# Two VectorE steps moved at the border of gate and down units, and the last tail sums moved between the layers, in a two-layer fp32 decoder step

## The chip, the cores and the metric

One core of one Trainium2 chip runs the whole step. The metric is the device time of one launch in microseconds, the median of a few runs; a profiled execution of the same program gives the span and the trace.

## The reference

```python
def _swiglu(x, w_gate, w_up, w_down):
    return (jax.nn.silu(x @ w_gate) * (x @ w_up)) @ w_down

def _layer(x, ...):
    x = _layer_norm(ALPHA * x + 0.5 * _swiglu(x, ffn1_w_gate, ffn1_w_up, ffn1_w_down), ln1_g, ln1_b)
    h = x @ w_in                      # pooling, window attention, cross attention, three gates
...
    x = _layer_norm(ALPHA * x + merged @ w_o, ln2_g, ln2_b)
    x = _layer_norm(ALPHA * x + 0.5 * _swiglu(x, ffn2_w_gate, ffn2_w_up, ffn2_w_down), ln3_g, ln3_b)
    return x, new_k, new_v, new_pool
```

There are 576 rows of x (512 of a prompt and 64 of a sample group), a model width of 1024, a hidden width of 2816 and two layers, so four feed-forward networks (FFNs). The change touches the FFNs and the normalisation between the two layers.

## The kernel before

**Arithmetic.** Activations lie transposed, 128 features on the partitions and two halves of 288 rows along the free axis. Each fp32 factor is split into a rounded part "hi" and a rest "lo", and each product of 128x128 weights with 128x288 activations takes three matmuls (hi by hi, hi by lo, lo by hi). The two halves of rows and the pairs of feature blocks form 2x2 block products, which the FFNs compute in Winograd's form of Strassen's scheme: a unit has seven products P1 to P7 in place of eight, and sums of weight blocks and of activation blocks feed them.

**Units.** An FFN is a list of units, `SEQ`: 22 gate-and-up units (G) and three parts of four down units (D). A part's D units come after the G units 0 to 6, 7 to 12 and 13 to 18, so each FFN has three borders G to D and three borders D to G, and the kernel has twelve of each. A G unit has 12 matmuls in a product (four pairs of blocks), a D unit 9. The first three G units (the head) and the last two hidden blocks (the tail) are computed without Strassen's scheme.

**TensorE (PE)** takes the products in the order of `RUN`. Between two units u and u+1 that order is P7 of u, P1 of u+1, P4 of u, P3 of u, and then P5, P6, P2 and P7 of u+1. P1, P6, P7 and P4 use one PSUM bank, `al`; P5 and P3 use `de`; P2 adds to `ep`. Since several products accumulate into a bank, PE has to wait until the other engines have read it: P3 of a G unit waits for the semaphore `de_read`, which VectorE's `sum_c22` (L1334) raises. In a D unit P7 waits for the first and P4 for the second increment of `al_dve`; VectorE's `onto_x` raises both, once after P6 and once after P7. `onto_x` adds the bank to x: by L1314 in a network's first part, and by a pipeline drain and L1317 in the other two.

**Weights.** SyncE loads a unit's raw weights. Their sums are VectorE's, in PSUM: `first_sums` (L1178, two sums at once), `second_sum` (L1183) and `third_sum` (L1188). Before `first_sums`, ScalarE copies one block into PSUM (`fill_a21`, L756). ScalarE rounds each product's weights to hi (`fill`, L719), one after another in the order P6, P7, a copy of P1's result (L811), P2, P1 of the next unit, P4, P3; VectorE (for sums, `rest_of_sum`, L1169) and GpSimd (for raw blocks) take the rests. Each engine works through its program in order, as `ffn` writes it for iteration u.

**Between the layers.** After the last unit PE computes the tail in eight products for each half of rows, and VectorE adds them to x in four steps for each half (`tail_onto_x`, L1402). `norm_head(0, 2)` on VectorE then normalises half 0 by blocks c = 0 to 7 (`scale`, L1426, and after it the rest of the block before, `rest_of_x`, L1484), with the tail sums of half 1 strewn in. PE starts the next network's head on the blocks of half 0 as they come (`head`); it may write the second bank of that head only after the last tail sum. Into the head's matmuls PE puts the `mean` of half 1 (ten matmuls on a matrix of ones) and later its `variance`; after the mean VectorE centers half 1 (`center`, L1415), ScalarE squares it, and after the variance VectorE scales it for PE's second half.

Of the kernel before, what the change touches and what calls it, by code (L numbers as in the profile page):

```python
# [13 lines left out]
D = 1024  # L14
KC = D // P
# [49 lines left out]
SEQ = []  # L65
# [111 lines left out]
def build(nc, wblk, wg, wd, wt_d, x0, mem0, cst_d, par_d, mks_d, mvs_d, kcs_d, vcs_d, sps_d,  # L177
          y_out, kT_out, v_out, poolp_out, pools_out, mk_out, mv_out, kc_out, vc_out):
    with ExitStack() as ctx:
# [979 lines left out]
        def _(dve):  # L1159
# [97 lines left out]
            def rest_of_hidden(fb, n, group):  # L1257
                forms = slice(*H_GROUPS[n][group])
                dve.wait_ge(h_hi, h_count(fb, n, group))
                nc.vector.tensor_tensor(htl[:, n % 3, forms, :], hf[:, forms, :],  # L1260
                                        hth[:, n % 3, forms, :].bitcast(F32), ALU.subtract).then_inc(h_lo, 1)
# [46 lines left out]
            def ffn(fb):  # L1308

                def onto_x(u, m, h, bank, first):  # L1310

                    xm = x[:, 2 * SEQ[u][2] + m, half(h)]
                    if first and SEQ[u][1] == 0:
                        return nc.vector.scalar_tensor_tensor(out=xm, in0=xm, scalar=ALPHA, in1=bank,  # L1314
                                                              op0=ALU.mult, op1=ALU.add)
                    dve.drain()
                    return nc.vector.tensor_tensor(xm, xm, bank, ALU.add)  # L1317

                for u in range(HEADS, FU + 1):
                    on, more = u < FU, u + 1 < FU  # L1320
                    g_old = HEADS < u and SEQ[u - 1][0] == "G"
                    d_old = HEADS < u and not g_old
                    d = on and SEQ[u][0] == "D"
                    j_old = SEQ[u - 1][1]
                    groups = H_GROUPS[j_old // 2] if g_old else []
                    r, r_old = u % 2, (u - 1) % 2

                    def sum_c22(unit):

                        dve.wait_ge(al_act, 2 * g_count(fb, unit))  # L1330
                        if unit == FU - 1:
                            dve.wait_ge(f_done, done(fb, unit, "P5"))
                        dve.drain()
                        nc.vector.tensor_tensor(c22[:, :], u3[:, :], de[unit % 2], ALU.add).then_inc(de_read, 1)  # L1334

                    if g_old and u > HEADS + 1:
                        sum_c22(u - 1)
                    if d_old:
                        dve.wait_ge(f_done, done(fb, u - 1, "P7"))
                        onto_x(u - 1, 1, 1, al[r_old], True).then_inc(al_dve, 1)  # L1340
                        onto_x(u - 1, 1, 1, de[r_old], False).then_inc(de_read, 1)
                    if on and u > HEADS:
                        rest_of_sum(fb, u, "P6")
                        third_sum(fb, u)
                        rest_of_sum(fb, u, "P7")
                    if u > HEADS + 1 and put_off(u - 2):
                        j = SEQ[u - 2][1]
                        rest_of_hidden(fb, j // 2, len(H_GROUPS[j // 2]) - 1 if j % 2 else 0)
                    if g_old:
                        dve.wait_ge(f_done, done(fb, u - 1, "P4"))  # L1350
                        dve.wait_ge(c11_silu, g_count(fb, u - 1))
                        nc.vector.scalar_tensor_tensor(out=hf[:, h_place(j_old, 0), :], in0=c11[:, :], scalar=0.5, in1=al[r_old],
                                                       op0=ALU.mult, op1=ALU.mult).then_inc(al_free, 1)
                        if not on:
                            dve.drain().then_inc(h_ready, 1)
                            rest_of_hidden(fb, j_old // 2, 1)
                        dve.wait_ge(f_done, done(fb, u - 1, "P3"))
                        nc.vector.tensor_tensor(c12[:, :], u2[:, :], de[r_old], ALU.add).then_inc(de_free, 1)
                    if d_old:
                        dve.wait_ge(f_done, done(fb, u - 1, "P4"))  # L1360
                        onto_x(u - 1, 1, 0, al[r_old], True).then_inc(al_free, 1)
                        dve.wait_ge(f_done, done(fb, u - 1, "P3"))
                        onto_x(u - 1, 0, 1, de[r_old], False).then_inc(de_free, 1)
                    if on and u > HEADS:
                        rest_of_sum(fb, u, "P3")
                    if g_old:
                        dve.wait_ge(c12_silu, g_count(fb, u - 1))
                        nc.vector.scalar_tensor_tensor(out=hf[:, h_place(j_old, 1), :], in0=c12[:, :], scalar=0.5,
                                                       in1=c22[:, :], op0=ALU.mult, op1=ALU.mult)
                    if more:  # L1370
                        first_sums(fb, u + 1)
                    if u == HEADS:
                        sum_c22(u)
                    if d:
                        dve.wait_ge(f_done, done(fb, u, "P6"))
                        onto_x(u, 0, 1, al[r], True).then_inc(al_dve, 1)
                    if g_old:
                        hidden_sums(fb, j_old)
                        if (j_old % 2 or j_old not in PARTED) and not put_off(u - 1):
                            rest_of_hidden(fb, j_old // 2, len(groups) - 1 if j_old % 2 else 0)  # L1380
                    elif d_old and SEQ[u - 1][2] == 3:
                        rest_of_hidden(fb, SEQ[u - 2 - SEQ[u - 1][2]][1] // 2, 0)
                    if more:
                        rest_of_sum(fb, u + 1, "P5")
                        second_sum(fb, u + 1)
                    if u == HEADS:
                        rest_of_hidden(fb, 1, 0)
                    if d:
                        dve.wait_ge(f_done, done(fb, u, "P2"))
                        onto_x(u, 0, 0, ep, True).then_inc(ep_free, 1)  # L1390
                for w in range(KC // 2):
                    tail_onto_x(fb, w, 0)
                    if w > 0:
                        tail_into_mean(w)
                    if fb % 2 == 0 and 0 < w < 3:
                        rest_w(pq(fb // 2, Q_IN), w - 1)

            def tail_onto_x(fb, w, h):

                dve.wait_ge(f_done, done(fb, "T", 2 * w + 1, h))  # L1400
                xw = x[:, 2 * w:2 * w + 2, half(h)]
                nc.vector.tensor_tensor(xw, xw, halves(pair[w % 2]), ALU.add).then_inc(tail_add, 1)  # L1402
# [61 lines left out]
            def norm_head(l, n):  # L1464
# [36 lines left out]
                for c in range(KC):  # L1501
                    scale(n, 0, c)
                    if c > 0:
                        rest_of_x(0, c - 1)
                    if n == 1 and c in (2, 5):
                        residual(2 + c // 5, 1)
                    if n == 2 and c in (1, 4):
                        tail_onto_x(fb - 1, 1 + c // 4, 1)
                rest_of_x(0, KC - 1)
                if n == 2:  # L1510
                    tail_onto_x(fb - 1, 3, 1)
                else:
                    residual(6, 1)
                    residual(7, 1)
                center(l, n, 1)
# [345 lines left out]
        def _(pe):  # L1861
# [165 lines left out]
            def head(fb):  # L2027
# [26 lines left out]
                def block(g, w, h):  # L2054
                    begin_block(g, w, h)
                    for c in range(KC):
                        chunk(g, w, h, c)
                        if fb and (g, w, h, c) == ((1, 0, 0, 1) if n == 1 else (1, 0, 0, 7)):
                            variance(l, n, 1)

                for h in range(2):

                    lag = (4, 2)[h]
                    for c in range(KC + lag):
                        if c < KC:
                            if c == 0:
                                begin_block(0, 0, h)
                            pe.wait_ge(xf_lo, x_count(fb, h, c))
                            chunk(0, 0, h, c)
                        if c >= lag:  # L2070
                            if c == lag:
                                begin_block(0, 1, h)
                            chunk(0, 1, h, c - lag)
                        if fb and (h, c) == (0, 4 if n == 1 else KC + 1):
                            mean(l, n, 1)
                    block(1, 0, h)
                    block(1, 1, h)
# [410 lines left out]
```

## Time and profile before

| | us |
|---|---|
| median of 3 runs | 2363.19 (2363.01 to 2365.28) |
| the profiled execution's own time | 2364.38 |
| its span (first to last instruction) | 2362.6 |
| PE busy | 2329.5 (99% of the span) |
| DVE (VectorE) busy | 1628.8 (69%) |
| ACT (ScalarE) busy | 1218.0 (52%) |
| POOL (GpSimd) busy | 646.5 (27%) |

Times in the rows are microseconds from the span's start. PE starts a matmul before the one ahead of it has ended, so matmuls of 0.29 us follow each other at steps of 0.13 us. Idle time is counted from the end of the last matmul, and the views name a wait only where that is over 0.15 us. The time that PE loses by a wait is therefore about 0.16 us more than the idle time shown.

### The profile page before, as it was taken

To read this page: it belongs to the slowest core of one execution; us is meant where nothing else is said; L and a number is where in the kernel's file an instruction comes from. 1 tells how busy PE (TensorE), PEld (TensorE's weight loads), DVE (VectorE), ACT (ScalarE), POOL (GpSimd) and SP (SyncE) were. 2 spreads that over 40 slices of the span, in tenths; PEclk is the share of its full clock that TensorE was granted. 3 is DMA by queue.
4 is the path that set the end of the run, shared out by engine and by line. 5 is a ranking of instruction groups with operands and counts; after the bars stand their busy time and mean duration, and the time that the engine had idled before them with its cause. 6 is when DMAs were issued, how large, how long until landed. Compare 5 with 4: busy or idle time off the path is not lost.

```text
span 2362.6 us, 44967 instructions
## 1 busy us (share of the span) xinstructions
PE 2329.5 (99%) x17537; PEld 2281.7 (97%) x17537; DVE 1628.8 (69%) x2722; ACT 1218.0 (52%) x2478; POOL 646.5 (27%) x573
## 2 busy tenths in 40 slices
PE   8999999999999999999999999999999999999998
PEld 8999999999999999999999999999999999999997
DVE  4878786755445787878578787766544458877775
ACT  5655555455323565555565556554552236665654
POOL 1334334230000233333423333342200021333333
PEclk9999999999999999999999999999999999999999
DMA  6222224222222122232213322333122231222221
GB/s 239 93 104 87 94 94 158 69 91 60 72 82 97 72 81 99 90 108 90 90 54 110 108 90 87 111 128 107 56 66 76 86 116 49 89 97 92 98 99 58
DMA packets 54482, 221.29 MB, mean 94 GB/s; under 512 B 15904, under 2 KB 18848, under 8 KB 41184
## 3 DMA queue, kind: packets, MB, share of 16 engines
q1 hardware_dynamic: 54272, 218.41, 27.0%
q8 instruction: 141, 2.31, 0.4%
q14 instruction: 69, 0.57, 0.1%
HBM read 213.58 MB, written 6.04 MB: 93 GB/s over the span
## 4 chain that ended last, share of the span: by engine, by line
PE 89%; DVE 7%; ACT 2%; DVEq 1%; issue 1%; DMA 0%; POOL 0%; ACTq 0%; SPq 0%; POOLq 0%
PE pair L2022 14%; PE pair L2024 14%; PE pair L2023 14%; PE pair L1865 10%; PE pair L1869 10%; PE pair L1867 10%; PE S L2022 2%; PE S L2024 2%; PE S L2023 2%; PE TP L1869 1%; PE TP L1867 1%; PE TP L1865 1%; PE TP L2203 1%; DVE htl L1260 1%; PE TP L2182 1%; PE S L1976 1%
## 5 line engine op out<-in xcount | busy, mean ns | idle before, releaser
L2023 PE MATMUL pair<-xtl,hiA 128*128 128x288 f32 x1216 | 358.8, 295 | 0.0
L2024 PE MATMUL pair<-xth,loA 128*128 128x288 f32 x1216 | 358.4, 295 | 0.0
L2022 PE MATMUL pair<-xth,hiA 128*128 128x288 f32 x1216 | 358.3, 295 | 0.0
L1766 POOL TENSOR_TENSOR loB<-rawB,hiB 128x512 fp32r<-128x512 f32 (+1 forms) x128 | 174.6, 1365 | 448.9 <-ACT hiB L719 448.9
L719 ACT ACTIVATE hiA<-TP 128x512 fp32r<-128x512 f32 (+1 forms) x372 | 194.0, 556 | 150.0 <-DVE TP L1183 72.2
L1169 DVE TENSOR_TENSOR loA<-TP,hiA 128x512 fp32r<-128x512 f32 (+1 forms) x372 | 236.3, 635 | 16.4 <-ACT hiA L719 13.2
L1766 POOL TENSOR_TENSOR loB<-rawA,hiB 128x512 fp32r<-128x512 f32 (+1 forms) x120 | 152.4, 1270 | 342.0 <-ACT hiB L719 342.0
L2024 PEld LDWEIGHTS pair<-xth,loA 128*128 128x128 f32 x1216 | 228.7, 188 | 0.0
L2023 PEld LDWEIGHTS pair<-xtl,hiA 128*128 128x128 f32 x1216 | 228.3, 188 | 0.0
L2022 PEld LDWEIGHTS pair<-xth,hiA 128*128 128x128 f32 x1216 | 228.0, 187 | 0.0
L1164 DVE TENSOR_TENSOR loA<-rawA,hiA 128x1024 fp32r<-128x1024 f32 x92 | 114.1, 1242 | 161.3 <-ACT hiA L706 160.8
L1865 PE MATMUL pair<-xh,hiA 128*128 128x288 f32 x960 | 211.5, 302 | 0.0
L1869 PE MATMUL pair<-xh,loA 128*128 128x288 f32 x960 | 205.4, 296 | 0.0
L1867 PE MATMUL pair<-xl,hiA 128*128 128x288 f32 x960 | 205.3, 295 | 0.0
L2022 PE MATMUL pair<-xth,hiB 128*128 128x288 f32 x608 | 180.6, 297 | 3.6 <-DVE c L1334 3.6
L2023 PE MATMUL pair<-xtl,hiB 128*128 128x288 f32 x608 | 179.4, 295 | 0.0
L2024 PE MATMUL pair<-xth,loB 128*128 128x288 f32 x608 | 178.8, 294 | 0.0
L2022 PE MATMUL pair<-hth,hiA 128*128 128x288 f32 x576 | 172.2, 299 | 1.6 <-DVE x L1317 1.6
L2024 PE MATMUL pair<-hth,loA 128*128 128x288 f32 x576 | 169.5, 294 | 0.0
L2023 PE MATMUL pair<-htl,hiA 128*128 128x288 f32 x576 | 169.4, 294 | 0.0
L1865 PEld LDWEIGHTS pair<-xh,hiA 128*128 128x128 f32 x960 | 153.6, 189 | 8.0 <-issue 7.0
L1782 POOL TENSOR_TENSOR wl_head<-rawA,wh_head 128x512 fp32r<-128x512 f32 x4 | 5.5, 1366 | 553.1 <-ACT wh_head L740 553.1
(400 smaller groups left out, 7012.4 us busy)
## 6 DMA issues: line engine op xcount, KB each, us to landing
rawA<-in_wblk SPq DMA_DIRECT2D x104, 512.0 KB, 3.4
rawA<-in_wg SPq DMA_DIRECT2D x44, 1024.0 KB, 4.8
rawB<-in_wg SPq DMA_DIRECT2D x44, 1024.0 KB, 4.8
rawB<-in_wd SPq DMA_DIRECT2D x24, 768.0 KB, 4.1
rawA<-in_wd SPq DMA_DIRECT2D x24, 768.0 KB, 4.4
rawA<-in_wt_d SPq DMA_DIRECT2D x4, 1024.0 KB, 4.8
rawB<-in_wt_d SPq DMA_DIRECT2D x4, 1024.0 KB, 4.9
mcs<-in_mks SPq DMA_DIRECT2D x2, 2048.0 KB, 11.3
```

The lines of the kernel that those rows point to most:

```text
L719: nc.scalar.activation(slot((hiA, hiB), prod, n), src, ACT.Copy).then_inc(f_hi, 1)
L1164: nc.vector.tensor_tensor(lo, raw_of(qq)[0][:, s, :], hi.bitcast(F32), ALU.subtract).then_inc(w_lo, 1)
L1169: nc.vector.tensor_tensor(slot((loA, loB), prod, n), sum_bank(prod, n), slot((hiA, hiB), prod, n).bitcast(F32), ALU.subtract).then_inc(f_l ...
L1260: nc.vector.tensor_tensor(htl[:, n % 3, forms, :], hf[:, forms, :], hth[:, n % 3, forms, :].bitcast(F32), ALU.subtract).then_inc(h_lo, 1)
L1766: nc.gpsimd.tensor_tensor(slot((loA, loB), prod, n), quarter(u, prod, n), slot((hiA, hiB), prod, n).bitcast(F32), ALU.subtract).then_inc(f ...
L1865: nc.tensor.matmul(out(h), wt[0], xt[0](h), start=(kk == 0), stop=False)
L1867: nc.tensor.matmul(out(h), wt[0], xt[1](h), start=False, stop=False)
L1869: last = nc.tensor.matmul(out(h), wt[1], xt[0](h), start=False, stop=(kk == nk - 1))
L1976: nc.tensor.matmul(S[:, h, 0:TH], ones, squares(c), start=(c == 0), stop=False)
L2022: nc.tensor.matmul(bank, wt_hi, xt[0], start=start, stop=False, skip_group_check=True)
L2023: nc.tensor.matmul(bank, wt_hi, xt[1], start=False, stop=False, skip_group_check=True)
L2024: last = nc.tensor.matmul(bank, wt_lo, xt[0], start=False, stop=i == n - 1, skip_group_check=True)
```

## The change

It moves three things and adds no work. First, at a border G to D, `sum_c22` of the last G unit stands in iteration u, ahead of `rest_of_sum` of P5 and `second_sum` for the first D unit, and no longer at the beginning of the next iteration. Second, at a border D to G, `onto_x` of the last D unit's P6 stands ahead of `first_sums` for the first G unit. Third, between the layers, the third and fourth tail sum of half 1 come after the scales of blocks 3 and 5 (before: after block 4, and after all blocks), PE's `mean` comes two blocks earlier and its `variance` three chunks earlier.

```diff
-                    if g_old and u > HEADS + 1:
+                    if g_old and u > HEADS + 1 and not d:
                         sum_c22(u - 1)
...
-                    if more:
+                    onto_first = d and SEQ[u + 1][0] == "G"
+                    if more and not onto_first:
                         first_sums(fb, u + 1)
                     if u == HEADS:
                         sum_c22(u)
                     if d:
                         dve.wait_ge(f_done, done(fb, u, "P6"))
                         onto_x(u, 0, 1, al[r], True).then_inc(al_dve, 1)
+                    if onto_first:
+                        first_sums(fb, u + 1)
...
+                    if more and not d and SEQ[u + 1][0] == "D":
+                        sum_c22(u)
                     if more:
                         rest_of_sum(fb, u + 1, "P5")
                         second_sum(fb, u + 1)
...
-                    if n == 2 and c in (1, 4):
-                        tail_onto_x(fb - 1, 1 + c // 4, 1)
+                    if n == 2 and c in (1, 3, 5):
+                        tail_onto_x(fb - 1, (c + 1) // 2, 1)
                 rest_of_x(0, KC - 1)
-                if n == 2:
-                    tail_onto_x(fb - 1, 3, 1)
-                else:
+                if n == 1:
...
-                        if fb and (g, w, h, c) == ((1, 0, 0, 1) if n == 1 else (1, 0, 0, 7)):
+                        if fb and (g, w, h, c) == ((1, 0, 0, 1) if n == 1 else (1, 0, 0, 4)):
                             variance(l, n, 1)
...
-                        if fb and (h, c) == (0, 4 if n == 1 else KC + 1):
+                        if fb and (h, c) == (0, 4 if n == 1 else KC - 1):
                             mean(l, n, 1)
```

The rows of VectorE's program at the first border G to D, as a difference (c_105 is `c22`, u_102 is ScalarE's copy of P7's bank; L1169 is the rest of P5's weights, L1183 the second sum, and the next L1169 the rest of P6's weights):

```order
 L1260 TENSOR_TENSOR htl<-hf,hth 128x1440
+L1334 TENSOR_TENSOR c_105<-u_102,pair 128x288
 L1169 TENSOR_TENSOR loA<-TP,hiA 128x384
 L1183 TENSOR_TENSOR TP<-rawB,TP 128x384
-L1334 TENSOR_TENSOR c_105<-u_102,pair 128x288
 L1169 TENSOR_TENSOR loA<-TP,hiA 128x384
 L1188 TENSOR_TENSOR S<-rawB,TP 128x384
```

`sum_c22` moved up past one weight rest and one weight sum; they now stand behind it, and all else keeps its order.

The rows of VectorE's program at the border D to G after the second part of a network (L1178 is `first_sums` of the coming G unit, L1317 is `onto_x` of the last D unit's P6; the two rows behind are the rest of P5's weights and the second sum):

```order
 L1317 TENSOR_TENSOR x<-x,pair 128x288 x2
 L1169 TENSOR_TENSOR loB<-S,hiB 128x384
-L1178 TENSOR_TENSOR TP<-S,rawB 128x1024
-L1317 TENSOR_TENSOR x<-x,pair 128x288
+L1317 TENSOR_TENSOR x<-x,pair 128x288
+L1178 TENSOR_TENSOR TP<-S,rawB 128x1024
 L1169 TENSOR_TENSOR loA<-TP,hiA 128x512
 L1183 TENSOR_TENSOR TP<-rawB,TP 128x512
```

The two have changed places; `onto_x` waits for P6 there, so `first_sums` and all that stands behind it wait for P6 too.

## Rows read from the trace of the kernel before

**Rows 1.** The page's first part: busy time and share of the span.

```profile
PE 2329.5 (99%) x17537; PEld 2281.7 (97%) x17537; DVE 1628.8 (69%) x2722; ACT 1218.0 (52%) x2478; POOL 646.5 (27%) x573
```

**Rows 2.** Waits of PE: total us, times, longest us.

```profile
PE pair L2022 <- DVE c L1334: 3.6, 12, 0.3
...
PE pair L2022 <- DVE x L1317: 1.6, 8, 0.2
```

**Rows 3.** Timeline of DVE, second border G to D: start, duration, instruction, idle before.

```profile
218.28 1.66 DVE L1260 TENSOR_TENSOR htl<-hf,hth 128x1440 fp32r<-128x1440 f32 x1 [1.47 <-ACT hth L767]
...
220.32 0.55 DVE L1183 TENSOR_TENSOR TP<-rawB,TP 128x384 f32<-128x384 f32 x1
220.96 0.46 DVE L1334 TENSOR_TENSOR c<-u,pair 128x288 f32<-128x288 f32 x1
...
225.14 0.97 DVE L1178 TENSOR_TENSOR TP<-S,rawA 128x768 f32<-128x768 f32 x1 [0.18 <-ACT S L756]
226.20 0.45 DVE L1317 TENSOR_TENSOR x<-x,pair 128x288 f32<-128x288 f32 x1
```

**Rows 4.** Timeline of ACT, the same border: fills of P6 and P7, P4, P3.

```profile
220.97 0.87 ACT L719 ACTIVATE hiA<-TP 128x384 fp32r<-128x384 f32 x2 [2.01 <-DVE TP L1183]
...
222.88 0.53 ACT L719 ACTIVATE hiB<-rawB 128x384 fp32r<-128x384 f32 x1
223.44 0.49 ACT L719 ACTIVATE hiB<-S 128x384 fp32r<-128x384 f32 x1
```

**Rows 5.** Timeline of PE, the same border: end of P4, P3, later P7.

```profile
220.98 0.29 PE L2024 MATMUL pair<-xth,loB 128*128 128x288 f32 x1
221.57 0.37 PE L2022 MATMUL pair<-xth,hiB 128*128 128x288 f32 x1 [0.29 <-DVE c L1334]
...
226.77 0.35 PE L2022 MATMUL pair<-hth,hiA 128*128 128x288 f32 x1
```

**Rows 6.** Timeline of DVE, second border D to G: first sums, two steps onto x.

```profile
250.61 1.23 DVE L1178 TENSOR_TENSOR TP<-S,rawB 128x1024 f32<-128x1024 f32 x1 [0.73 <-ACT S L756]
251.94 0.45 DVE L1317 TENSOR_TENSOR x<-x,pair 128x288 f32<-128x288 f32 x1
...
254.50 0.45 DVE L1317 TENSOR_TENSOR x<-x,pair 128x288 f32<-128x288 f32 x1
```

**Rows 7.** Timeline of PE, the same border: end of P6, P7, P4.

```profile
250.87 0.29 PE L2024 MATMUL pair<-hth,loA 128*128 128x288 f32 x1
...
252.54 0.37 PE L2022 MATMUL pair<-hth,hiA 128*128 128x288 f32 x1 [0.20 <-DVE x L1317]
...
255.39 0.30 PE L2022 MATMUL pair<-hth,hiB 128*128 128x288 f32 x1
```

**Rows 8.** Timeline, both borders of a network's first part: onto x, P7; P4.

```profile
124.85 0.45 DVE L1314 SCALAR_TENSOR_TENSOR x<-x,pair 128x288 f32<-128x288 f32 x1
125.61 0.29 PE L2022 MATMUL pair<-hth,hiA 128*128 128x288 f32 x1
...
152.58 0.45 DVE L1314 SCALAR_TENSOR_TENSOR x<-x,pair 128x288 f32<-128x288 f32 x1
153.64 0.30 PE L2022 MATMUL pair<-hth,hiB 128*128 128x288 f32 x1
```

**Rows 9.** Timeline between the layers, DVE and PE.

```profile
1187.22 0.50 DVE L1426 SCALAR_TENSOR_TENSOR x<-x,par,S 128x288 f32<-128x288 f32 x1
1187.65 0.51 DVE L1484 SCALAR_TENSOR_TENSOR xtl<-x,par,xth 128x288 fp32r<-128x288 f32 x1
...
1189.56 0.40 PE L1865 MATMUL pair<-xth,hiB 128*128 128x288 f32 x1 [1.80 <-DVE x L1402]
...
1195.87 0.45 DVE L1415 TENSOR_TENSOR x<-x,TP 128x288 f32<-128x288 f32 x1 [6.36 <-PE TP L1963]
...
1206.60 0.37 PE L1865 MATMUL pair<-xbh,wh_head 128*128 128x288 f32 x1 [1.03 <-DVE xbl L1484]
```

**Rows 10.** Stretch between the layers: busy times, then granted clock (PEclk), DMA, GB/s.

```profile
1209.00:1211.60 2.60, 2.60 (x12) 2.60 (x12) 2.52 (x6) 2.60 (x7) 0.00 (x0) 0.50 0.01 3
```

## The prediction

> **What bounds the kernel now.** I read the page first: PE is busy 99% of the span and no other engine is near that [rows 1]. So only two things can move the time: PE's own waits, and new ones. Next I read PE's waits. At the borders they are tiny: twelve waits for `sum_c22` (L1334) with 3.6 us idle in all, and eight for `onto_x` (L1317) with 1.6 us [rows 2]. These are PE's idle times after the last matmul's end; with the 0.16 us that the pipelining hides, and some 0.08 us because the first matmul after a wait takes 0.37 us and not 0.29 us [rows 5], a border costs more than it shows. The third reading is the timeline of VectorE (DVE), ScalarE (ACT) and PE around one border of each kind, to see what comes behind the wait; there it shows whether a removed wait stays removed. Last I read the stretch between the layers, where PE waits 1.80 us for a tail sum, then 1.03 us for the first block of half 1 [rows 9], and then runs at a granted clock of 0.50 (the lower level, 1.2 GHz) for 2.6 us [rows 10].
>
> **Border G to D, what is removed.** The last matmul of P4 starts at 220.98, so P3 was due at 221.11; it starts at 221.57, and `c22` has ended at 221.42 [rows 3, 5]. That is 0.46 us, and 0.08 us for the slow first matmul: 0.53 us. Twelve borders: 6.4 us. In the new order `sum_c22` follows the hidden rest L1260, which ends at 219.94. With the gap of 0.09 us that its drain leaves (second sum's end at 220.87, `c22` at 220.96) it would run from 220.03 to 220.48, well ahead of 221.11. This wait goes.
>
> **Border G to D, where it goes.** What is late next is the second sum. From the end of L1260 to the end of L1183 the trace has 0.93 us [rows 3]; behind `c22` that ends at 220.48 + 0.93 = 221.41, 0.54 us later. ACT stands waiting for just that instruction: 2.01 us idle, released by L1183 [rows 4]. Then ACT works through its fills without a gap from 220.97 to the end of P4's fill at 223.41, and begins P3's fill at 223.44 [rows 4]. Its fills overlap by about 0.1 us, so some 0.14 us of the 0.54 us is absorbed there and P3's fill comes 0.40 us later. It cannot come earlier by P3's own end, although PE ends P3 sooner, because ACT is still busy. Behind it stand, each waiting for the one ahead: the rest of P3's weights on DVE, ACT's copy L756, `first_sums` L1178 (its idle time ended by L756), and only then `onto_x` [rows 3], for whose `al_dve` PE's P7 waits. In the trace `onto_x` ends at 226.65 and P7 starts at 226.77, with a first matmul of 0.35 us [rows 5]: P7 has no slack at all. With +0.40 us `onto_x` ends at 227.05 and P7 starts at about 227.19, which is 0.42 us later than before, though PE would be ready 0.53 us earlier. So a wait of some 0.95 us takes the place of one of 0.5 us, four products later. In a network's first part `onto_x` has no drain and ends at 125.30 against P7 at 125.61 [rows 8]; +0.40 us gives 125.70 and P7 at 125.84, 0.23 us later and 0.08 us for the restart: 0.31 us. Sum: 8 x 0.42 + 4 x 0.31 = **+4.6 us** in place of -6.4 us. Bounds: if ACT or DVE absorbs 0.2 us more, +2.3 us; if ACT absorbs nothing, +6.2 us. PE gets none of it back later: between this point and the next border it has no wait that the loss could fill.
>
> **Border D to G, what is removed.** P6's last matmul starts at 250.87, and nine matmuls of P2 follow, so P7 was due at 252.18; it starts at 252.54, 0.15 us after `onto_x` has ended at 252.39 [rows 6, 7]. With the slow first matmul 0.44 us at eight borders. In the first parts the step has no drain: it spares the drain's gap of 0.09 us and overlaps the step ahead by 0.07 us, as L1484 does L1426 [rows 9], which leaves about 0.27 us, too short for the list of waits. Sum: 8 x 0.44 + 4 x 0.27 = 4.6 us. In the new order `onto_x` needs only P6, which ends at 251.16, so it runs from 251.20 to 251.65, and P7 starts on time.
>
> **Border D to G, where it goes.** `first_sums` had started at 250.61, half a microsecond before P6's end [rows 6, 7]. Now it starts when `onto_x` is through, at 251.58: +0.97 us. Everything DVE does next hangs on it: ACT's fill of P5, its rest, the second sum, P2 onto x, and then the `onto_x` of P7's bank, at 254.50 to 254.95 [rows 6]; 4.34 us from the start of `first_sums` to that end, without a gap that could absorb anything except ACT's round trip, which is itself in the chain. So that `onto_x` ends at 255.92. PE's P4 waits for it. It started at 255.39 [rows 7]; freed from the first wait it would be due at 254.95, but can start only at 255.92 + 0.15 = 256.07. That is 0.68 us later than before, with the slow first matmul 0.76 us. In the first parts the same `onto_x` ends at 153.03 with P4 at 153.64 [rows 8]; shifted by 0.95 us it gives P4 at 154.12, with the slow first matmul 0.55 us later than before. Sum: 8 x 0.76 + 4 x 0.55 = **+8.3 us** in place of -4.6 us. Bounds: 0.1 us less or more at each place, +7 to +9.5 us.
>
> **Between the layers.** The last tail sum moves ahead of two scales and three rests, which follow each other at steps of 0.43 us [rows 9]: 2.15 us earlier. PE's wait is 1.80 + 0.16 = 1.96 us, so it goes, or 0.1 us of it stays. The mean follows 2.0 us earlier by that, and 0.8 us by its new place two blocks ahead (six matmuls): the centering, at 1195.87 now, at about 1193.1. From there to PE's first matmul on half 1 at 1206.60 the chain (centering, squares, variance, root, reciprocal, scale) takes 10.7 us [rows 9]. The variance moves three chunks earlier too, which is what keeps this chain whole; ACT's finishing of half 0 ahead of the root gives the same 2.8 us. So PE starts half 1 at about 1203.8: **-2.8 us**. If the clock then keeps its higher level, another 1.0 us comes back: in [rows 10] twelve matmuls take 2.6 us, and at 0.13 us apart they take 1.6 us. The idle time just ahead shrinks by 0.7 us; I take half of that: **-3.3 us**, bounds -1.5 to -4.
>
> **Sum.** +4.6 + 8.3 - 3.3 = +9.6 us. The profiled execution took 2364.4 us (span 2362.6 us), 1.2 us above the median of the runs; on the median the sum gives 2363.2 + 9.6 = **2372.8 us**. About 0.2%, 4.7 us, is what a measurement of this kernel can tell from no change.
>
> **A rule against the trace.** The list of waits shows the border waits of PE and who ends them [rows 2]. The Trainium skill (Perfetto Trace Analysis, Optimization Strategy) says to look for the gaps on the most contended engine, find which instruction ends each, and make that one start or complete sooner. By it the sum would be -6.4 - 4.6 - 3.3 = -14.3 us; by the timelines it is +9.6 us. The rule is right on which instruction to look at and says nothing about what is displaced. What it would give is the first rival.
>
> **Rivals.** *The waits go and nothing takes their place*: 2363.2 - 14.3 = 2348.9 us. For it speaks that exactly the two named releasers move ahead; against it that P7 starts 0.12 us after its `onto_x` already [rows 3, 5] and P4 0.44 us after its own [rows 6, 7], with shifts of 0.40 and 0.97 us to take. It decides at slacks of about 1 us; chance 0.12. *One kind of border keeps its gain*: if ACT's queue hides the late second sum, -6.4 + 8.3 - 3.3 = -1.4 us, 2361.8 us (chance 0.06); if the chain behind `first_sums` has slack that the rows hide, +4.6 - 4.6 - 3.3 = -3.3 us, 2359.9 us (chance 0.04). *The layers give nothing*, because the early mean or variance makes PE stand where it had matmuls before: +12.9 us, up to 2377 us (chance 0.08); for it speaks that PE takes both in its order and cannot pass them, against it that seven chunks of three matmuls, 2.7 us of PE's work, lie between the bank that the last tail sum frees and the mean's new place. The forecast has 0.70.
>
> **Numbers.** Slower by over 0.2%: forecast and the last rival, 0.78. Within 0.2%: the two half cases, 0.10. Faster: 0.12. The range goes from 2361.5 us (it takes in the larger of the half cases) to 2377 us; left out are the first rival and the smaller half case, 0.16. Alone, the forecast's own bounds give 2369 to 2376 us.
>
> **What would show it.** In the profile of the changed kernel PE's waits should no longer name L1334, and should name `onto_x` for P7 behind each border G to D (idle about 0.6 to 0.8 us, twelve times) and for P4 behind each border D to G (about 0.5 to 1.0 us, twelve times): some 16 to 20 us of idle time in place of 5.2 us. `second_sum` should end 0.54 us later from L1260, and ACT's idle time there grow by as much. The wait of 1.80 us at 1189.56 should be gone and the first matmul of half 1 come about 2.8 us earlier against the end of the tail. The prediction is wrong if P7 and P4 start without a wait: then some fill or rest that I put in the chain was ready earlier than its row says.

## The result, and the profile after

| | before | changed |
|---|---|---|
| median of five runs, us | 2363.87 | 2373.94 |
| profiled execution's own time, us | 2364.4 | 2373.7 |
| its span, us | 2362.6 | 2371.9 |

The change makes the kernel slower: the ratio to the kernel before is 1.004, with a 95% interval from 1.0028 to 1.0052, or +6.6 to +12.3 us. One of the five runs of the changed kernel took 2501.98 us at a mean granted clock of 0.85 and is left out of the ratio. The forecast was 2372.8 us.

PE's waits in the changed kernel (total us, times, longest us; the old L2022 is now L2025) answer to [rows 2]:

```profile
PE pair L2025 <- issue: 8.4, 12, 0.8
...
PE pair L2025 <- DVE x L1317: 7.8, 8, 1.0
PE pair L2025 <- DVE x L1314: 2.2, 4, 0.5
```

`c22` (L1334) is gone from the list. In its place stand twelve waits that the view cannot name ("issue"), and twelve for `onto_x`: 18.4 us of idle time where 5.2 us were. The timeline tells what the first twelve are. The same two borders as in [rows 3 to 7], in the timeline of the changed kernel (start, duration, instruction, idle before):

```profile
218.90 1.66 DVE L1260 TENSOR_TENSOR htl<-hf,hth 128x1440 fp32r<-128x1440 f32 x1 [1.48 <-ACT hth L767]
220.66 0.45 DVE L1334 TENSOR_TENSOR c<-u,pair 128x288 f32<-128x288 f32 x1
...
221.49 0.55 DVE L1183 TENSOR_TENSOR TP<-rawB,TP 128x384 f32<-128x384 f32 x1
...
226.18 0.97 DVE L1178 TENSOR_TENSOR TP<-S,rawA 128x768 f32<-128x768 f32 x1
227.24 0.46 DVE L1317 TENSOR_TENSOR x<-x,pair 128x288 f32<-128x288 f32 x1
...
222.14 0.88 ACT L719 ACTIVATE hiA<-TP 128x384 fp32r<-128x384 f32 x2 [2.55 <-DVE TP L1183]
...
227.79 0.37 PE L2025 MATMUL pair<-hth,hiA 128*128 128x288 f32 x1 [0.75 <-issue]
...
252.29 0.46 DVE L1317 TENSOR_TENSOR x<-x,pair 128x288 f32<-128x288 f32 x1 [1.37 <-PE pair L2027]
252.67 1.23 DVE L1178 TENSOR_TENSOR TP<-S,rawB 128x1024 f32<-128x1024 f32 x1
...
253.22 0.30 PE L2025 MATMUL pair<-hth,hiA 128*128 128x288 f32 x1
...
257.15 0.37 PE L2025 MATMUL pair<-hth,hiB 128*128 128x288 f32 x1 [0.97 <-DVE x L1317]
```

At the border G to D `c22` ends at 221.11, in time for P3. The second sum (L1183) ends 1.48 us after L1260, 0.55 us later than in [rows 3], and ACT's idle time grows from 2.01 to 2.55 us. P7 begins at 227.79, 0.09 us after its `onto_x` has ended at 227.70: that is the wait which the list calls "issue" (the prediction expected `onto_x` by name), and at all twelve borders P7 begins within 0.11 us of an `onto_x`'s end. At the border D to G, P7 (253.22) no longer waits, `first_sums` (L1178) starts behind `onto_x`, and P4 waits 0.97 us.

To price each place I compare the starts of the same matmul, counted from the first, in two traces; both have 17,537. Each border then shows as a step (means over the four networks, of the level behind the border less the level ahead of it):

| step in PE's start, changed minus before, us | predicted | measured |
|---|---|---|
| border G to D: part 0 / 1 / 2 | 0.31 / 0.42 / 0.42 | 0.31 / 0.40 / 0.43 |
| border D to G: part 0 / 1 / 2 | 0.55 / 0.76 / 0.76 | 0.54 / 0.78 / 0.78 |
| the four networks together, each from ahead of its first border to behind its last | 12.9 | 12.9 |
| between the layers | -3.3 | -2.4 |

That makes 10.5 us; the span grew by 9.3 us. The rest lies where the change does nothing: PE is about 0.2 us earlier after the start of the program and some 0.45 us earlier in each layer's first projections. Other runs below show shifts of that size too, from -0.8 to +1.9 us after the start.

### The profile page after: what moved, and what is told of

It reads as the page before. It is cut to its first block, busy times and chain, and to the rows that moved or that the text cites. A ratio compares the mean times of both kernels' runs of the same rounds, so it can differ in the third digit from the quotient of the medians.

```text
span 2371.9 us, 44967 instructions
## 1 busy us (share of the span) xinstructions
PE 2328.4 (98%) x17537; PEld 2279.4 (96%) x17537; DVE 1629.5 (69%) x2722; ACT 1218.2 (51%) x2478; POOL 646.5 (27%) x573
## 4 chain that ended last, share of the span: by engine, by line
PE 91%; DVE 5%; ACT 2%; issue 1%; DVEq 1%; DMA 0%; ACTq 0%; POOL 0%; SPq 0%; POOLq 0%
PE pair L2025 15%; PE pair L2027 15%; PE pair L2026 15%; PE pair L1868 10%; PE pair L1872 10%; PE pair L1870 10%; PE S L2025 2%; PE S L2027 2%; PE S L2026 2%; PE TP L1872 1%; PE TP L1868 1%; PE TP L1870 1%; PE TP L2206 1%; PE TP L2185 1%; PE S L1979 1%
## 5 line engine op out<-in xcount | busy, mean ns | idle before, releaser
L2025 PE MATMUL pair<-xth,hiA 128*128 128x288 f32 x1216 | 358.3, 295 | 0.0
L1169 DVE TENSOR_TENSOR loA<-TP,hiA 128x512 fp32r<-128x512 f32 (+1 forms) x372 | 236.4, 636 | 28.8 <-ACT hiA L719 26.5
L2025 PEld LDWEIGHTS pair<-xth,hiA 128*128 128x128 f32 x1216 | 228.0, 187 | 0.0
L2025 PE MATMUL pair<-hth,hiA 128*128 128x288 f32 x576 | 171.9, 299 | 8.4 <-issue 8.4
L2025 PE MATMUL pair<-xth,hiB 128*128 128x288 f32 x608 | 179.8, 296 | 0.0
```

The source lines that it names most:

```text
L1169: nc.vector.tensor_tensor(slot((loA, loB), prod, n), sum_bank(prod, n), slot((hiA, hiB), prod, n).bitcast(F32), ALU.subtract).then_inc(f_l ...
L2025: nc.tensor.matmul(bank, wt_hi, xt[0], start=start, stop=False, skip_group_check=True)
```

## The experiments

The traces put prices beside causes; the runs below take the causes apart. Each ratio is to the kernel before on the same chip (medians 2364.9 and 2364.4 us).

**One part of the change at a time.** `x1_gd` has the change's lines for `sum_c22` alone, `x2_dg` those for `first_sums` and `onto_x` alone, `x3_layer` those between the layers alone; in this order the line of each that tells most:

```diff
+                    if more and not d and SEQ[u + 1][0] == "D":
+                        sum_c22(u)
...
+                    if onto_first:
+                        first_sums(fb, u + 1)
...
+                    if n == 2 and c in (1, 3, 5):
```

> The kernel before with the edit at the border G to D alone. Theory (the wait moves): PE's P3 starts on time, but the second sum comes 0.54 us later, ACT's fills 0.40 us later, and PE's P7 of the next D unit waits 0.7 to 0.9 us at twelve borders: +4.6 us, about 2368.5 us, and the list of PE's waits shows about 8 us of idle time for P7. Rival (the wait simply goes): -6.4 us, about 2357.5 us, P7 without a wait.

> The kernel before with the edit at the border D to G alone. Theory (the wait moves): PE's P7 starts on time, first_sums comes 0.97 us later with everything behind it, and P4 waits for its own bank 0.7 to 1.1 us at twelve borders: +8.3 us, about 2372 us. Rival (the wait simply goes): -4.6 us, about 2359 us, P4 without a wait.

> The kernel before with the edit between the layers alone. Theory: half 1 starts about 3.0 us earlier, but some 0.7 us is given back where PE's head waits for weight rests that stand behind a sum of x on DVE: -2.3 us. Rival by the prediction: all of -3.3 us stays. Rival (the layers give nothing): 0. The traces, not the times, tell the first two apart: a wait of about 0.5 us some 18 us behind the first matmul of half 1.

| | median, us | ratio, 95% interval | in us | PE's steps in the trace |
|---|---|---|---|---|
| `x1_gd` | 2367.71 | 1.0015 [1.0006, 1.0023] | +1.4 to +5.4 | +4.4 |
| `x2_dg` | 2373.47 | 1.0037 [1.0023, 1.0050] | +5.4 to +11.8 | +8.3 |
| `x3_layer` | 2361.37 | 0.9985 [0.9977, 0.9994] | -5.4 to -1.4 | -2.4 |

Both rivals of a simple gain (-6.4 and -4.6 us) fall. The lists of PE's waits, the first line from `x1_gd`, the others from `x2_dg`:

```profile
PE pair L2024 <- issue: 8.2, 12, 0.8
...
PE pair L2025 <- DVE x L1317: 7.8, 8, 1.0
...
PE pair L2025 <- DVE x L1314: 2.2, 4, 0.5
```

Each part alone makes just its own share of the waits of the whole. For `x3_layer` the time excludes 0, but not -3.3 us; that rival falls by the trace.

**What the layers gave.** The timeline of `x3_layer`: DVE's tail sums (L1402) and rests of blocks (L1484), a weight rest of GpSimd (POOL), PE's waits and its first matmul on half 1:

```profile
1184.84 1.35 DVE L1484 SCALAR_TENSOR_TENSOR xtl<-x,par,xth 128x288 fp32r<-128x288 f32 x1
...
1186.54 0.64 DVE L1484 SCALAR_TENSOR_TENSOR xtl<-x,par,xth 128x288 fp32r<-128x288 f32 x1
1187.10 0.74 DVE L1402 TENSOR_TENSOR x<-x,pair 128x576 f32<-128x576 f32 x1
...
1188.18 0.51 DVE L1484 SCALAR_TENSOR_TENSOR xtl<-x,par,xth 128x288 fp32r<-128x288 f32 x1
...
1184.57 1.30 POOL L1780 TENSOR_TENSOR loB<-rawA,hiB 128x512 fp32r<-128x512 f32 x1 [1.91 <-ACT hiB L740]
...
1187.23 0.40 PE L1863 MATMUL pair<-xth,wh_head 128*128 128x288 f32 x1
...
1187.89 0.40 PE L1863 MATMUL pair<-xth,hiB 128*128 128x288 f32 x1
...
1188.75 0.40 PE L1863 MATMUL pair<-xth,hiB 128*128 128x288 f32 x1 [0.20 <-DVE xtl L1484]
...
1193.92 0.45 DVE L1415 TENSOR_TENSOR x<-x,TP 128x288 f32<-128x288 f32 x1 [3.68 <-PE TP L1961]
...
1204.36 0.37 PE L1863 MATMUL pair<-xbh,wh_head 128*128 128x288 f32 x1
```

The same rest and the last tail sum in the kernel before:

```profile
1184.29 0.51 DVE L1484 SCALAR_TENSOR_TENSOR xtl<-x,par,xth 128x288 fp32r<-128x288 f32 x1
...
1188.76 0.75 DVE L1402 TENSOR_TENSOR x<-x,pair 128x576 f32<-128x576 f32 x1
```

The wait of 1.80 us [rows 9] is gone, but three short ones (the slow first matmuls of 0.40 us mark them) stand in its place. VectorE is late there: the third tail sum, moved ahead of the rest of block 3, pushes that rest (1184.84) beside a weight rest of GpSimd (1184.57 to 1185.87), and it takes 1.35 us where it took 0.51 us before; in the other three traces with the new order it takes 1.32 to 1.34 us. So the last tail sum comes 1.55 us earlier (1187.10 against 1188.76, less the 0.11 us by which DVE is ahead in this trace), not 2.15 us. The first two short waits end with steps behind that slow rest (the rest that ends at 1187.18, the tail sum that ends at 1187.84), the third with a rest that the tail sum's 0.74 us holds up as well. As an estimate from these rows, with 0.51 us in place of 1.35 us all three would come in time for PE to within 0.1 us. This is read from the traces; no run puts that rest elsewhere.

Half 1 starts at 1204.36, and PE is 0.14 us ahead there: 2.1 us earlier than in [rows 9], not 2.8. Another 1.0 us comes from the clock, which did not fall in this trace, and then 0.7 us are given back: 14 us after the first matmul of half 1, PE is 3.1 us ahead (3.2 with the start's 0.1); when the head's third unit has begun, 2.4 us are left. The list of waits names L1274, the weight rests, three times in that trace instead of twice.

**Where a border's wait goes if the next bank is served first.** `x4_gd_onto` adds to `x1_gd` the exchange that the change makes at D to G, in the first D unit:

```diff
+                    onto_first = d and SEQ[u - 1][0] == "G"
+                    if more and not onto_first:
                         first_sums(fb, u + 1)
...
                         onto_x(u, 0, 1, al[r], True).then_inc(al_dve, 1)
+                    if onto_first:
+                        first_sums(fb, u + 1)
```

> The edit at the border G to D, and in addition onto_x of P6 ahead of first_sums in the first D unit. Theory (a chain without slack: whatever stands ahead pays at the next bank): P7's wait goes, first_sums and what follows it comes 0.5 to 1.0 us later still, and P4 of that D unit waits about 1 to 1.6 us: +8.5 us against the kernel before, about 4 us slower than with the edit G to D alone. Rival (P7's wait is all that the edit costs): about -6 us against the kernel before.

The median is 2368.40 us, the ratio 1.0017 [1.0008, 1.0026], the trace's steps +4.8 us. Neither expectation holds: the wait moves from P7 to P4, as the theory says, but at about the price of `x1_gd`, not 4 us more. The timeline at the same border:

```profile
224.96 0.46 DVE L1317 TENSOR_TENSOR x<-x,pair 128x288 f32<-128x288 f32 x1
225.33 0.96 DVE L1178 TENSOR_TENSOR TP<-S,rawA 128x768 f32<-128x768 f32 x1
226.38 0.46 DVE L1247 TENSOR_TENSOR hf<-hf 128x288 f32<-128x288 f32 x1
226.91 0.56 DVE L1169 TENSOR_TENSOR loA<-TP,hiA 128x384 fp32r<-128x384 f32 x1
...
228.57 1.00 DVE L1317 TENSOR_TENSOR x<-x,pair 128x288 f32<-128x288 f32 x2
...
225.63 0.29 PE L2027 MATMUL pair<-hth,hiA 128*128 128x288 f32 x1
...
229.13 0.37 PE L2027 MATMUL pair<-hth,hiB 128*128 128x288 f32 x1 [1.00 <-issue]
```

P7 (225.63) is on time and P4 (229.13) is not. Here DVE itself is full from L1317 on, without idle time over 0.15 us: `onto_x` and `first_sums` stand in a row either way, and what comes behind both comes at the same time. L1260 starts at 217.66 in this trace and at 218.50 in `x1_gd`; the first of the two L1317 at the end (P7's) starts 10.91 and 10.90 us behind it. I had counted `first_sums`' delay as new; it was an exchange within a full stretch, and only the bank that is hit changes.

**Taking the loss away at its source.** If the late second sum is the cause at G to D, DVE should do what can wait last. `x5_htl` moves the hidden rest (L1260, 1.66 us) behind P5's rest, the second sum and `sum_c22`:

```diff
-                        if (j_old % 2 or j_old not in PARTED) and not put_off(u - 1):
+                        if (j_old % 2 or j_old not in PARTED) and not put_off(u - 1) and not last_g:
...
+                    if last_g:
+                        sum_c22(u)
+                        rest_of_hidden(fb, j_old // 2, len(groups) - 1)
```

> The kernel before, where at a border G to D sum_c22 stands right behind the second sum and the rest of the hidden rows (L1260, 1.66 us) behind both. Theory (the loss came from the second sum being late, and the hidden rest is what can wait): second sum and sum_c22 are both early, PE's P3 and P7 start on time at twelve borders: -5.5 to -6.4 us, about 2357.5 us. Rival (the hidden rest is needed by P6 just as soon): PE's P6 or P7 waits instead, 0 to +10 us.

At D to G, `first_sums` is needed early for its P5 half only. `x6_split` computes it in two halves, with `onto_x` between them; P7's fill then waits for the semaphore step of the second sum, which DVE takes behind the second half:

```diff
-                        first_sums(fb, u + 1)
+                        first_sum(fb, u + 1, "P5")
...
                         onto_x(u, 0, 1, al[r], True).then_inc(al_dve, 1)
+                        first_sum(fb, u + 1, "P7")
```

> The kernel before, where at the border D to G first_sums is cut in two halves of 512: P5's half, then onto_x of P6, then P7's half. Theory (P5's half is what the chain behind first_sums hangs on): P7 starts on time, P5's fill no later than before, P4 on time: -3 to -4.6 us, about 2359.5 us. Rival (half a step, a drain and one more instruction delay the chain as the change does): 0 to +4 us with waits of P4.

Medians 2358.69 us, ratio 0.9974 [0.9964, 0.9984] (-8.5 to -3.8 us), and 2360.41 us, ratio 0.9985 [0.9976, 0.9994] (-5.7 to -1.4 us). In the networks PE gains 6.3 us in `x5_htl` and 3.5 us in `x6_split`. The timeline of `x5_htl`, G to D:

```profile
216.48 0.55 DVE L1183 TENSOR_TENSOR TP<-rawB,TP 128x384 f32<-128x384 f32 x1
218.35 0.46 DVE L1334 TENSOR_TENSOR c<-u,pair 128x288 f32<-128x288 f32 x1 [1.31 <-ACT u L869]
218.72 1.65 DVE L1260 TENSOR_TENSOR htl<-hf,hth 128x1440 fp32r<-128x1440 f32 x1
...
224.96 0.46 DVE L1317 TENSOR_TENSOR x<-x,pair 128x288 f32<-128x288 f32 x1
...
225.54 0.35 PE L2026 MATMUL pair<-hth,hiA 128*128 128x288 f32 x1
```

The second sum fills time in which DVE had waited for ACT, `c22` is early, and P7 starts 0.13 us after the matmul ahead of it. The timeline of `x6_split`, D to G (L1186 is half of `first_sums`, L1327 `onto_x`):

```profile
250.13 0.70 DVE L1186 TENSOR_TENSOR TP<-S,rawB 128x512 f32<-128x512 f32 x1 [0.73 <-ACT S L756]
250.92 0.45 DVE L1327 TENSOR_TENSOR x<-x,pair 128x288 f32<-128x288 f32 x1
251.29 0.69 DVE L1186 TENSOR_TENSOR TP<-S,rawB 128x512 f32<-128x512 f32 x1
...
251.69 0.29 PE L2037 MATMUL pair<-hth,hiA 128*128 128x288 f32 x1
...
254.47 0.31 PE L2037 MATMUL pair<-hth,hiB 128*128 128x288 f32 x1
```

P7 and P4 both start at a step of 0.13 us. The fourth network gains only 0.3 us where the others gain about 1.0: at its second part DVE stands idle for 0.44 us ahead of L1327, which the view puts to "issue", and P7 waits. The same happens at the border G to D behind it (L1327 at 2251.89 in this trace), and `x7_all` and `x8_quarters` have both. Such stops of DVE, 0.42 to 0.46 us and put to "issue", stand at three other places in the kernel before and at eight in each of these three kernels. So they are not a matter of the border alone; what they are is not settled.

**All three places, and the head.** `x7_all` puts `x5_htl`, `x6_split` and `x3_layer` together. `x8_quarters` also moves the last two weight rests of the head ahead of sums that PE takes later:

```diff
-                sums_of_x(fb, 1)
                 rest_of_quarter(fb, 2)
                 rest_of_quarter(fb, 3)
+                sums_of_x(fb, 1)
```

> The last two put together with the change's edit between the layers. Theory (three independent places): -5.5 to -6.4, -3 to -4.6 and -2.3 us, together about -12 us, 2351 us. Rival (an earlier PE meets the next wait at every border): less than half of that, over 2357 us.

> The version of three places, and in addition in the head on DVE the last two weight rests ahead of the sums of x. Theory (what the layers gave back was the wait for those rests): 0.5 to 0.7 us faster than the version without, and the wait of PE for the rests is gone from the trace. Rival (the sums of x are needed just as soon, or something else holds PE): no difference, or a wait for the sums of x in its place.

`x7_all`: 2351.07 us, ratio 0.9942 [0.9929, 0.9956], which is -16.8 to -10.4 us; the trace's steps are -10.0 us in the networks and -2.4 us between the layers. `x8_quarters`: 2349.51 us, ratio 0.9935 [0.9923, 0.9948]. It is 1.6 us below `x7_all`, more than expected: the wait for the rests of the head goes at three places, not one, each worth 0.7 us in the trace (the kernel before has it in two other networks' heads already); 0.7 us of the 2.1 us does not show in the spans, since this trace started 0.7 us later. No border wait is left in the lists of waits of the two; for the head's rests that of `x7_all` still has

```profile
PE pair L1882 <- DVE loB L1284: 1.0, 3, 0.3
```

and that of `x8_quarters` has nothing.

## Why the prediction was right

**Border G to D: right, mechanism and size.** Forecast +4.6 us; 4 x 0.31 + 4 x 0.40 + 4 x 0.43 = 4.6 us in the changed kernel, 4.4 us in `x1_gd`. The second sum 0.54 us later (measured 0.55), P7 hit four products behind. `x5_htl` shows the cause from the other side: with the second sum early, both waits vanish.

**Border D to G: right, mechanism and size.** Forecast +8.3 us, measured 4 x 0.54 + 8 x 0.78 = 8.4 us in the changed kernel, 8.3 us in `x2_dg`. The chain behind `first_sums` had no slack, and `x6_split` shows that it hangs on one half of that instruction.

**Between the layers: the mis-sized term.** Forecast -3.3 us, made of -2.8 and -0.5; measured -2.4 us, made of -2.1 (the prediction kept VectorE's scales and rests at steps of 0.43 us, but one rest took 1.35 us beside GpSimd's weight rest, so the tail sum came 1.55 and not 2.15 us earlier and the wait of 1.96 us became three short ones and not 0 or 0.1), -1.0 (the whole of the clock's cost came back, not half) and +0.7 us (a wait for weight rests in the head, which the text did not see). The total lies inside the text's bounds of -1.5 to -4, in part by luck: the part of the clock that the text held back and the wait that it did not see nearly cancel.

**The sum.** +9.6 us were forecast, +9.3 us is the growth of the span, +9.5 us that of the ratio. That the sum came nearer than its terms is luck: the start and the projections, where the change does nothing, gave back 1.1 us, and the layers fell 0.9 us short.

**The rivals.** That the waits simply go (2348.9 us) is refuted for this order of DVE's program, and the rule behind it is not: `x7_all` takes the same three waits away, at the borders without displacing anything that is due, and lands at 2351.07 us. That one kind of border keeps its gain falls with `x1_gd` and `x2_dg`, each slower alone, and that the layers give nothing with `x3_layer` (-5.4 to -1.4 us). The Trainium skill (Perfetto Trace Analysis, Optimization Strategy) asks for the releasing instruction to start or complete sooner; the trace agrees where DVE paid with idle time (`x5_htl`), and disagrees where it paid with another instruction that was due.

## What to carry to other kernels

When an instruction is moved ahead on an in-order engine, look at what it passes: if another engine stands idle waiting for that one, the wait is not removed but reappears a few steps on, often larger. Look for the instruction on that engine which nobody waits for soon (here 1.66 us of hidden rests, or the second half of a double sum) and move or split that one instead. Do not take the durations of the steps that are pushed for granted either: one took 1.35 us in place of 0.51 us in its new place. Where a view names "issue" as the releaser, the timelines of the neighbouring engines can tell the real one, as they do for P7 here.

## What the runs showed of the hardware

**The clock.** The granted clock of PE falls between the layers in some traces and not in others, and not always at the same place. In all six traces with the old order there (the kernel before, `x1_gd`, `x2_dg`, `x4_gd_onto`, `x5_htl`, `x6_split`) PE has the wait of 1.80 us; the clock fell once in four of them, twice in `x6_split`, and not in `x2_dg`. In the four traces with the new order (the changed kernel, `x3_layer`, `x7_all`, `x8_quarters`) it fell in none. The windows of `x6_split` (PE busy, then others, then the granted clock) show both falls, the first right behind the wait of 1.80 us, the second, like that in [rows 10], behind PE's three waits for the first blocks of half 1:

```profile
1187.50:1190.00 2.50, 2.50 (x12) 2.50 (x12) 0.00 (x0) 0.89 (x2) 2.05 (x2) 0.50 0.00 0
1207.50:1210.00 2.50, 2.50 (x11) 2.50 (x12) 2.50 (x7) 2.18 (x6) 0.00 (x0) 0.52 0.01 3
```

0.50 is the lower level (1.2 GHz). Beside `x2_dg` at the same matmul, a fall costs 1.0 us in the kernel before and 1.5 us in `x5_htl`; but 0.7 us of the kernel before's was hidden, since without it PE meets the wait for the weight rests. The runs' mean granted clocks fit a cost that comes and goes within one kernel: the 45 runs of the kernel before on the two chips of the experiments have 0.997 (10), 0.998 (30) or 0.999 (5), and the 25 runs with the new order that stand in the ratios have 0.998 (6) or 0.999 (19). So the edit between the layers seems to take this cost away as well. That is argued from these traces and means, and what decides in a given run was not tried.

**VectorE beside GpSimd.** The rest of block 3 (L1484 in `x3_layer`, 128x288) took 0.51 us in the kernel before. In the four traces with the new order it started while a weight rest of GpSimd (1.3 us) was running, took 1.32 to 1.35 us and ended 0.31 to 0.32 us after GpSimd's instruction.
